# The scan of a two-layer diffusion step: five edits to the recurrence of the RWKV-7 layer

## Chip, cores and metric

One Trainium2 chip, one core of it. Counted is the device time of one launch in microseconds; the smaller the better.

## The reference

One step of a two-layer backbone over 512 latent tokens and 128 context tokens (D = 1024, inner width E = 2048): a Hyena layer (input projection, short and long convolutions, output projection), then a bidirectional RWKV-7 layer. The change is in the second layer's recurrence alone. Each of 32 heads has a 64 x 64 state S, run forward and backward over the tokens:

```python
def step(S, inp):                       # per head; w decay, a, b, k, v, r of token t
    r_t, w_t, k_t, v_t, a_t, b_t = inp
    sa = jnp.einsum("bhvk,bhk->bhv", S, a_t)
    S = S * w_t[:, :, None, :] + sa[..., :, None] * b_t[..., None, :] + v_t[..., :, None] * k_t[..., None, :]
    return S, jnp.einsum("bhvk,bhk->bhv", S, r_t)
o_f, s_f = _wkv7_scan(r_h, decay_h[0], k_dir[0], v_h, -kk, kk * iclr_h[0], s0_f, False)
o_b, s_b = _wkv7_scan(r_h, decay_h[1], k_dir[1], v_h, -kk, kk * iclr_h[1], s0_b, True)
```

Everything is float32. Outputs are the two token streams and the context's last states in both directions.

## The kernel before

The kernel runs in stages, one after the other: start-up, the input projection of the Hyena layer, its convolutions, the projections of the second layer (middle), the recurrence (`rwkv_scan`, from about 1709 to 2660 us of the profile) and the last projection. The change touches `rwkv_scan` and three constant tables.

`rwkv_scan` takes the heads in 16 pairs (two heads fill the 128 partitions, one in each half) and the 640 tokens in ten chunks of 64 (eight latent, two context). Inside a chunk the recurrence is solved by matrices of 64 x 64 per head, chunk and direction. For a pair there are four groups of pieces, each named by a short word; a word with a star is the step that takes the piece's result out of PSUM:

- preparation: `lora` (two low-rank projections, ScalarE's sigmoids), `scan` (running sums of the decay rates inside a chunk, on VectorE), `exps` (three exponentials a direction on ScalarE), `b0`, `ka`, `kd`, `tilde`, `ar` (keys and gains), the bonus;
- main: scores `sb` and `sk` (masked by sb*, sk*), the transposes `V`, `tb`, `tk`, `CT`, and the inverse of a triangular matrix in six levels: F starts as I + C on the lowest level, and for each of five levels `M1` (VectorE masks F), `T` (F transposed by TensorE, T* masks it into M2T), `Y` = C times M1 (Y* masks), `Z` = M2T times Y (Z* adds it to F). Then `Q`, F under the two causal masks;
- chain: eight steps n of the state, each `W` (right side from the state and the values), W* (ScalarE), `U` (Q times W), U* (ScalarE), `S` (update in PSUM), S* (VectorE scales it by the chunk's decay and adds the decayed old state `Sd`, which GpSimd makes). Then `O`, the outputs, and `fin`, the last states;
- afterwards: `center`, `sums`, `rstd`, `wider`, `spread`, `out`: the group norm and the gate.

The order of all this is written out by hand, once: the list `ORDER` holds the pieces of one round with the lag of each, every engine walks through it and does its own pieces in that order (`walk`), and semaphores make each wait for what it needs. So no engine passes a piece of its own that still waits. In a round four pairs are in work: one is prepared, one is in its main part, one in its chain, one in its norm. The pieces with scores and transposes share two pairs of PSUM banks (`ring`): a piece waits until the piece two before it has been taken, by VectorE or ScalarE as `TAKER` says.

TensorE works on 64 x 64 tiles of its array: `mm` with 64 rows and 64 columns uses one of four tiles (row half x column half), and a float32 matmul is two instructions. Pieces whose chunks lie in both halves of the list `CHUNK` use all four tiles in turn; `CT`, `U` and half of the chain use two. In every piece the two heads write the same PSUM bank, in different partitions.

## Time and profile before

| | |
|---|---|
| median of 3 runs | 2837.83 us (2827.73 to 2838.91) |
| profiled execution, span | 2824.4 us |
| TensorE busy | 2554.6 us, 90% |
| VectorE busy | 1799.1 us, 64% |
| ScalarE busy | 658.0 us, 23% |
| GpSimd busy | 442.8 us, 16% |

All durations below come from the profiled execution; the shares of the span are averages over stages of different kinds. How to read the rows: an instruction has its line, engine, operation, the tiles that it writes and reads, its shape and its duration; several of one kind in a row are merged (x40). PE is TensorE, PEld its weight loads, DVE VectorE, ACT ScalarE, POOL GpSimd. Lines 105 to 119 are small helpers that every matmul, VectorE and ScalarE operation goes through, so the tiles tell what an operation is: e_bn is the buffer of C, F and the scores with r, e_Yi is Y, e_M is M1, e_bt and e_kt are the transposed keys, e_CT is C transposed, e_kn holds the other scores.
### The profile page before, as it was taken

The page shows a single profiled execution, that of the slowest core. Times are in us where ns is not written, and L with a number is a line of the kernel's source. Part 1 is how long each engine was busy: PE and PEld are TensorE (multiplying, and loading weights), DVE is VectorE, ACT ScalarE, POOL GpSimd, SP SyncE. Part 2 cuts the span into 40 slices and gives each one's busy share as a digit, 9 for nine tenths or more (in the row PEclk, how much of TensorE's full clock was granted, in tenths as well). Part 3 has the DMA queues.
Part 4 walks back from the last instruction along what each step waited for, and adds up shares of the span by engine and source line. Part 5 has one row for each costly group of instructions (what it writes and reads, how often), then busy time and mean ns, then how long its engine had stood idle before and what let it go on. Part 6 is the DMA issues. An engine that isn't in the chain of part 4 may idle for free. (4 is left out here: it accounts for less than half of the span.)

```text
span 2824.4 us, 72603 instructions
## 1 busy us (share of the span) xinstructions
PE 2554.6 (90%) x33002; PEld 1738.7 (62%) x33002; DVE 1799.1 (64%) x2772; ACT 658.0 (23%) x1202; POOL 442.8 (16%) x548
## 2 busy tenths in 40 slices
PE   6999999989999689999999994788888889988699
PEld 2777777634454343467777773677777777777443
DVE  4656565578999802355544445889998989897101
ACT  3101000112111102210000114445545544552100
POOL 2444444300000001000000000112211211111100
PEclk8999999989999899999999996899999999999699
DMA  5232323511322065323233221011111111110351
GB/s 208 81 109 92 103 94 106 200 45 47 103 75 66 10 229 192 112 88 119 99 121 121 99 81 59 20 42 32 46 36 37 38 40 42 31 45 17 111 196 52
DMA packets 180393, 243.12 MB, mean 86 GB/s; under 512 B 22472, under 2 KB 127256, under 8 KB 178933
## 3 DMA queue, kind: packets, MB, share of 16 engines
q1 hardware_dynamic: 167890, 194.97, 21.4%
q0 software_dynamic: 11552, 43.27, 3.8%
q8 instruction: 259, 4.24, 0.6%
q14 instruction: 48, 0.39, 0.0%
q10 hardware_dynamic: 644, 0.24, 0.0%
HBM read 184.95 MB, written 53.49 MB: 84 GB/s over the span
## 5 line engine op out<-in xcount | busy, mean ns | idle before, releaser
L2030 POOL TENSOR_SCALAR e_Sd<-e_S,e_pcd 128x64 f32<-128x64 f32 x256 | 165.4, 662 | 773.8 <-DVE e_S L108 310.9
L105 PE MATMUL ps<-hT_sum,hS 128*128 128x320 f32 x768 | 217.1, 433 | 0.0
L105 PEld LDWEIGHTS ps<-hT_sum,hS 128*128 128x128 f32 x768 | 143.8, 190 | 55.6
L105 PE MATMUL ps<-m_w,m_y 128*128 128x320 f32 (+1 forms) x496 | 166.4, 491 | 0.0
L105 PE MATMUL ps<-hT,hw 128*128 128x320 f32 x512 | 150.9, 439 | 9.0 <-DVE hT L113 9.0
L105 PE MATMUL ps<-f_w,f_y 128*128 128x512 f32 x320 | 141.1, 604 | 10.5 <-DMA f_y<-scratch_y_d 9.7
L105 PEld LDWEIGHTS ps<-m_w,m_y 128*128 128x128 f32 x496 | 94.6, 193 | 63.7 <-issue 36.3
L105 PEld LDWEIGHTS ps<-hT,hw 128*128 128x128 f32 x512 | 98.9, 193 | 50.4 <-issue 11.0
L1251 POOL DMA_DIRECT2D scratch_rkvz_d<-m_w x64 | 34.6, 541 | 559.6 <-DVE m_w L116 438.2
L105 PEld LDWEIGHTS ps<-f_w,f_y 128*128 128x128 f32 x320 | 61.7, 194 | 89.5 <-issue 77.8
L105 PE MATMUL ps<-m_o,m_y 128*128 128x320 f32 (+2 forms) x416 | 114.8, 433 | 0.0
L462 POOL TENSOR_TENSOR hS<-hw 128x512 f32<-128x512 f32 x64 | 82.7, 1293 | 182.4 <-PE ps L105 182.4
L105 PE MATMUL ps<-hsd,conv_room 128*128 128x512 f32 x224 | 100.3, 594 | 4.5 <-DVE hsd L116 4.2
L105 PE MATMUL ps<-conv_room 128*128 128x512 f32 x224 | 100.6, 596 | 0.0
L105 PE MATMUL ps<-tab,e_bn 64*64 64x64 f32 x3840 | 94.7, 228 | 6.6 <-issue 3.6
L105 PEld LDWEIGHTS ps<-m_o,m_y 128*128 128x128 f32 x416 | 78.0, 190 | 34.1 <-issue 3.8
L119 ACT ACTIVATE m_w<-ps 128x320 f32<-128x320 f32 (+1 forms) x34 | 15.9, 468 | 339.9 <-PE ps L105 339.9
L108 DVE SCALAR_TENSOR_TENSOR hcv<-hpad,col,hcv 128x641 f32<-128x641 f32 x96 | 90.6, 943 | 2.3
L105 PEld LDWEIGHTS ps<-tab,e_bn 64*64 64x64 f32 x3840 | 81.5, 140 | 14.3 <-DVE e_bn L116 7.2
L105 PE MATMUL ps<-conv_room,X 128*128 128x256 f32 x256 | 63.3, 404 | 28.9 <-DVE X L116 28.9
L108 DVE SCALAR_TENSOR_TENSOR hpad<-ps,col,hu 128x192 f32<-128x192 f32 (+2 forms) x112 | 41.2, 405 | 69.0 <-PE ps L105 68.9
L105 PE MATMUL ps<-e_Yi,e_M2T 64*64 64x64 f32 x3200 | 71.8, 232 | 13.8 <-issue 7.0
(317 smaller groups left out, 5595.1 us busy)
## 6 DMA issues: line engine op xcount, KB each, us to landing
hw<-in_hy_w_in SPq DMA_DIRECT2D x64, 512.0 KB, 5.1
scratch_rkvz_d<-m_w POOLq DMA_DIRECT2D x64, 320.0 KB, 2.7
m_room<-in_ada_w SPq DMA_DIRECT2D x24, 512.0 KB, 6.4
scratch_vx_d<-hot POOLq DMA_DIRECT2D x32, 320.0 KB, 5.2
conv_room<-scratch_vx_d SPq DMA_DIRECT2D x8, 1280.0 KB, 9.1
aw<-in_ada_w SPq DMA_DIRECT2D x8, 1024.0 KB, 17.7
f_w<-in_rw_w_o SPq DMA_DIRECT2D x32, 256.0 KB, 3.9
m_x<-in_rw_w_k SPq DMA_DIRECT2D x6, 1024.0 KB, 5.6
```

The lines of the kernel that those rows point to most:

```text
L105: return nc.tensor.matmul(out, lhsT, rhs, start=first, stop=last)
L108: return nc.vector.scalar_tensor_tensor(out=out, in0=in0, scalar=scalar, in1=in1, op0=op0, op1=op1)
L119: return nc.scalar.activation(out, in_, f, **kw)
L462: po_.did(nc.gpsimd.tensor_tensor(S[n][:, :, :], p, q, op), ("S", g, n))
L1251: po.dma_start(A["rkvz_d"][BIG.index(b), u * P:(u + 1) * P, :], rout[m % U]).then_inc(s_o[m % U], 16)
L2030: po_.did(nc.gpsimd.tensor_scalar(Sd[:, q, :], S_at[:, n, q, :], pcd[i % 3][:, u:u + 1], None, MUL), ("Sd", i, n))
```

## The change

All in `rwkv_scan`; shapes, loads, stores and the order of what stays are the same.

- *Predicated copies.* sb* writes C by copies under a mask (both directions into one matrix, whose diagonal is set to one once) in place of products with a mask; so the sum of the two directions (`C`) goes. F's first level is one product in place of two operations. Z* copies the new blocks into F under the level's mask in place of adding; so Y needs no mask.
- *Y\* goes to ScalarE*, as a plain copy, and so does the first product of the key bonus (`kr`).
- *F is transposed by five full 128 x 128 transposes* (two chunks by two halves each) in place of 20 tile matmuls.
- *The old state goes through TensorE*: W's piece first adds the state, times the identity, into the bank of the new state; S* then only scales, the two latent chains in one operation. GpSimd's `Sd` goes, and with it its places in `ORDER`.
- *Padded running sums.* The decay rates lie with one zero column per chunk (65 columns), so one running sum, forward or over the reversed view, gives both the sum up to a token and the sum before it; the three operations that made them go, and the exponentials read the padded array.
- *Layout.* The chunks of a pair are kept by head and slot (`slot_of`, `half_of`), and in scores, transposes, Y and Z each row half of the array writes its own PSUM bank; the four tiles take turns in another order.

The core of the diff (of `ORDER` only the places of `Sd` and `C` go and `kr` is added; score masking of sk* and the readers of the new layout are left out):

```diff
+    half_of = lambda h, c: HEADS[h ^ crossed(c)]
+    slot_of = lambda h, c: 2 * (PLACE[c] % 5) + h
+    unit_of = lambda a, h, c: a[half_of(h, c), slot_of(h, c), :]
     RING, WU, SS, WIDE = 2, 4, 5, 6
     U_AT = 4 * C
...
-        sg, ic, e2, lb, kd = two("sg"), two("ic"), two("e2"), two("lb"), two("kd")
+        rb, ic, e2, lb, kd = two("rb"), two("ic"), two("e2"), two("lb"), two("kd")
+        sg = [sb(f"e_sg{d}", [P, NC, C + 1]) for d in range(2)]
+        here_of = lambda d: sg[d][:, :, 1 - d:C + 1 - d]
+        past_of = lambda d: sg[d][:, :, d:C + d]
...
-        bn = sb("e_bn", [P, 3, 2, NC, C])
+        br = [sb(f"e_br{b}", [P, 2, NC, C]) for b in range(2)]
+        C_, F = (sb(f"e_{n}", [P, NC, C]) for n in ("C", "F"))
         kn = [sb(f"e_kn{b}", [P, 2, 2, NC, C]) for b in range(2)]
...
-        TAKER = {"sb": dv_, "sk": dv_, "V": ac_, "tb": ac_, "tk": ac_, "CT": ac_, "T": dv_, "Y": dv_, "Z": dv_, "O": ac_,
+        TAKER = {"sb": dv_, "sk": dv_, "V": ac_, "tb": ac_, "tk": ac_, "CT": ac_, "T": dv_, "Y": ac_, "Z": dv_, "O": ac_,
...
-
-                def decayed(i, n):
-
-                    for s, d, m, c, q in STEPS[n]:
-                        if not (has_state(s, m) and has_next(s, m)):
-                            continue
-                        if n:
-                            wait(dv_, "S", i, n - 1)
-                        else:
-                            wait(ac_, "S0", i)
-                            wait(dv_, "end", i, 1)
-                        u = unit(d, c)
-                        po_.did(nc.gpsimd.tensor_scalar(Sd[:, q, :], S_at[:, n, q, :], pcd[i % 3][:, u:u + 1], None, MUL), ("Sd", i, n))
-                walk({"Sd": decayed})
+                for d in range(2):
...
-                                last = tiles(bank[g][:, n * P:(n + 1) * P], src[d][:, at_chunk(c)], ab[i % 3][:, :, d, at_chunk(c)], g)
+                                for h, hh in enumerate(HEADS):
+                                    last = mm(bank[h][half_of(h, c), n * P:(n + 1) * P], src[d][hh, at_chunk(c)], ab[i % 3][hh, :, d, at_chunk(c)])
...
+                def turn_f(i, lv):
+
+                    wait(dv_, "F", i, lv)
+                    pair_free("T", i, lv)
                     for n in range(5):
-                        for g in range(2):
-                            last = tiles(bank[g][:, at_chunk(n)], lhsT(5 * g + n), rhs(5 * g + n), g)
-                    return last
-
-                def turn_f(i, lv):
-                    wait(dv_, "F", i, lv)
-                    pe_.did(product(pair_free("T", i, lv), lambda p: F[:, p, :], lambda p: eye2), ("T", i, lv))
+                        last = nc.tensor.transpose(flat_pair(("T", i, lv))[:, n * P:(n + 1) * P], F[:, 2 * n:2 * n + 2, :].rearrange("p h t -> p (h t)"), ident)
+                    pe_.did(last, ("T", i, lv))
...
-                    pe_.did(product(pair_free("Y", i, lv), lambda p: CT[:, p, :], lambda p: M1[:, p, :]), ("Y", i, lv))
+                    bank = pair_free("Y", i, lv)
+                    for n in range(5):
+                        for h, a in ((0, 0), (1, 1), (1, 0), (0, 1)):
+                            last = mm(bank[a][HEADS[h], at_chunk(n)], CT[HEADS[a], 2 * n + h, :], M1[HEADS[a], 2 * n + h, :])
+                    pe_.did(last, ("Y", i, lv))
...
+                def old_state(i, n):
+
+                    chains = [x for x in STEPS[n] if has_state(*x[0:3:2]) and has_next(*x[0:3:2])]
+                    for t, (s, d, m, c, q) in enumerate(chains):
+                        tiles(ps[:, SS, at_chunk(q)], eye2, S_at[:, n, q, :], t == 0, False)
 
...
+                    old_state(i, n)
...
+                def take_y(i, lv):
+                    taken(Y[:, :, :], ("Y", i, lv))
...
-                        bias = col_of(A0 + d, j) if q else col_w0(d, j)
-                        ac_.did(act((sg, ic)[q][d][:, half], ps[:, WIDE + d, 0:T // 2], ACT.Sigmoid, bias=bias), ("took", "lora", j, q, h))
+                            if q:
+                                wait(dv_, "k", j - 1, d)
+                            else:
+                                wait(ac_, "exp", j - 1, d)
+                        src, bias = ps[:, WIDE + d, 0:T // 2], col_of(A0 + d, j) if q else col_w0(d, j)
+                        if q:
+                            ac_.did(act(ic[d][:, half], src, ACT.Sigmoid, bias=bias), ("took", "lora", j, q, h))
+                        else:
+                            ac_.did(act(here_of(d)[:, 5 * h:5 * h + 5, :], src.rearrange("p (c n) -> p c n", n=C), ACT.Sigmoid, bias=bias), ("took", "lora", j, q, h))
 
                 def std(s):
...
-                    e1, e3 = ab[j % 3][:, 1, d, :], ab[j % 3][:, 0, d, :]
-                    ac_.did(act(e2[d][:, :], e1, ACT.Exp, scale=DECAY_MAX), ("e2", j, d))
-                    ac_.did(act(e3, e3, ACT.Exp, scale=-DECAY_MAX))
-                    wait(ac_, "e2", j, d)
-                    ac_.did(act(e1, e1, ACT.Exp, scale=-DECAY_MAX), ("exp", j, d))
+                    if j >= 3:
+                        wait(pe_, "O", j - 3)
+                    chunks = lambda x: x.rearrange("p (c t) -> p c t", t=C)
+                    ac_.did(act(chunks(e2[d][:, :]), here_of(d), ACT.Exp, scale=DECAY_MAX), ("e2", j, d))
+                    ac_.did(act(chunks(ab[j % 3][:, 0, d, :]), past_of(d), ACT.Exp, scale=-DECAY_MAX))
+                    ac_.did(act(chunks(ab[j % 3][:, 1, d, :]), here_of(d), ACT.Exp, scale=-DECAY_MAX), ("exp", j, d))
...
+                def key_bonus(j):
+                    wait(dv_, "kd", j, 0)
+                    if j:
+                        wait(dv_, "bonus_in", j - 1)
+                    ac_.did(act(kr[:, :], ic[0][:, :], ACT.Copy, scale=col_of(R_K, j)), ("kr", j))
...
+                def scores_b(i, part):
+                    wait(pe_, "sb", i, part)
+                    for other in B_PARTS[0:B_PARTS.index(part)]:
+                        wait(dv_, "C", i, other)
+                    if i:
+                        wait(pe_, "CT", i - 1)
+                    else:
+                        wait(dv_, "ones")
+                    src = pair_of(("sb", i, part), 4 * P)
+                    if part < 2:
+                        src = src.rearrange("p h (n q t) -> p q h n t", q=2, t=C)
+                        strict, whole = (over(mk[:, part, q, :], 2, 4) for q in range(2))
+                        dv_.did(vec.copy_predicated(heads_of(C_[:, :, :])[:, :, 0:4, :], strict.bitcast(U32), src[:, 0, :, :, :]), ("C", i, part))
+                        dv_.did(tt(heads_of(br[i % 2][:, part, :, :])[:, :, 0:4, :], src[:, 1, :, :, :], whole, MUL), ("took", "sb", i, part))
+                    else:
+                        src = src[:, :, 0:4 * C].rearrange("p h (d q t) -> p q d h t", d=2, q=2)
+                        for d in range(2):
+                            strict = spread_over(mk[:, d, 0, :], 2)
+                            if d:
+                                wait(dv_, "C", i, 2, 0)
+                            dv_.did(vec.copy_predicated(C_[:, 8:NC, :], strict.bitcast(U32), src[:, 0, d, :, :]), ("C", i, 2, 0) if d == 0 else ("C", i, 2))
+                        whole = mk[:, :, 1, :].rearrange("p d (o n) -> p d o n", o=1).to_broadcast([P, 2, 2, C])
+                        dv_.did(tt(br[i % 2][:, :, 8:NC, :], src[:, 1, :, :, :], whole, MUL), ("took", "sb", i, part))
...
-                def both_ways(i):
...
                     for part in range(3):
-                        wait(dv_, "took", "sb", i, part)
-                    dv_.did(tt(C_, C_, F, ADD), ("C", i))
...
-                    dv_.did(tt(F, C_, spread_over(between[:, 0, :], NC), MUL), ("F-", i))
-                    wait(dv_, "F-", i)
-                    dv_.did(tt(F, F, spread_over(eye2, NC), ADD), ("F", i, 1))
+                        wait(dv_, "C", i, part)
+                    if i:
+                        wait(dv_, "Q", i - 1)
+                    dv_.did(tt(F[:, :, :], C_[:, :, :], spread_over(between[:, 0, :], NC), MUL), ("F", i, 1))
...
-                    src = pair_of(("Z", i, lv), 5 * C).rearrange("p g (c n) -> p g c n", n=C)
-                    dv_.did(tt(grouped(F), grouped(F), src, ADD), ("took", "Z", i, lv))
+                    src = pair_of(("Z", i, lv), 5 * C).rearrange("p h (n t) -> p h n t", t=C)
+                    dv_.did(vec.copy_predicated(heads_of(F[:, :, :]), over(between[:, lv, :], 2, 5).bitcast(U32), src), ("took", "Z", i, lv))
...
-                    wait(po_, "Sd", i, n)
+                    if n == 0:
+                        for d in range(2):
+                            wait(dv_, "end", i, d)
+                    keep = pcd[i % 3][:, n:2 * NC - 2 - n:2 * NC - 3 - 2 * n].rearrange("p (q o) -> p q o", o=1).to_broadcast([P, 2, C])
+                    src = ps[:, SS, 0:2 * C].rearrange("p (q n) -> p q n", q=2)
+                    dv_.did(tt(S_at[:, n + 1, 0:2, :], src, keep, MUL), ("S", i, n))
                     for s, d, m, c, q in STEPS[n]:
-                        src, keep = ps[:, SS, at_chunk(q)], pcd[i % 3][:, unit(d, c):unit(d, c) + 1]
-                        dst = Sfin[:, d, :] if (s, m) == ("p", 1) else S_at[:, n + 1, q, :]
-                        if has_state(s, m):
-                            dv_.did(stt(dst, src, keep, Sd[:, q, :], MUL, ADD), ("S", i, n))
-                        else:
-                            dv_.did(ts(dst, src, keep, None, MUL), ("S", i, n))
+                        if s == "p":
+                            dst = Sfin[:, d, :] if m == 1 else S_at[:, n + 1, q, :]
+                            dv_.did(ts(dst, ps[:, SS, at_chunk(q)], pcd[i % 3][:, unit(d, c):unit(d, c) + 1], None, MUL), ("S", i, n))
 
                 def scan(j, d):
...
-                    dv_.did(vec.tensor_tensor_scan(e1, chunk, sg[d][:, :], 0.0, MUL, ADD), ("cum", j, d))
-                    wait(dv_, "cum", j, d)
-                    if d == 0:
-                        dv_.did(tt(e3, e1, sg[d][:, :], SUB), ("c", j, d))
-                    else:
-                        tot = chunks(e1)[:, :, C - 1:C].to_broadcast([P, NC, C])
-                        dv_.did(tt(chunks(e3), tot, chunks(e1), SUB), ("left", j))
-                        wait(dv_, "left", j)
-                        dv_.did(tt(e1, e3, sg[d][:, :], ADD), ("c", j, d))
+                    sums = sg[d][:, :, :].rearrange("p c t -> p (c t)")
+                    sums = sums[:, ::-1] if d else sums
+                    dv_.did(vec.tensor_tensor_scan(sums, chunk, sums, 0.0, MUL, ADD), ("c", j, d))
...
-                    if d == 0:
-                        if j:
-                            wait(dv_, "bonus_in", j - 1)
-                        dv_.did(ts(kr[:, :], ic[d][:, :], col_of(R_K, j), None, MUL), ("kr", j, d))
-                    else:
-                        wait(dv_, "kr", j, 0)
+                    if d == 1:
...
-    put("between", np.concatenate([((row >> (l + 1)) == (c >> (l + 1))) & ((row >> l) != (c >> l)) for l in levels], 1).astype(f))
+    put("between", np.concatenate([((row >> (l + 1)) == (c >> (l + 1))) & ((row >> l) != (c >> l)) | (row == c) & (l == 0) for l in levels], 1).astype(f))
```

## Rows read from the trace of the kernel before

**Rows 1.** Busy time by stretch: us; PE, PEld, DVE, ACT, POOL; clock, DMA, GB/s.

```profile
2176.70:2232.30 55.60, 48.77 (x1704) 41.67 (x1696) 49.82 (x85) 26.65 (x54) 11.70 (x16) 0.97 0.14 39
...
2563.50:2612.10 48.60, 39.37 (x1613) 35.52 (x1614) 32.16 (x60) 12.96 (x32) 6.81 (x16) 1.00 0.06 19
2612.10:2660.00 47.90, 33.91 (x634) 28.54 (x633) 9.73 (x30) 8.66 (x25) 7.09 (x14) 0.62 0.06 17
```

**Rows 2.** Waits of TensorE, 1854.4 to 2612.9: us in total, times, longest.

```profile
PE ps L105 <- DVE e_M2T L116: 22.1, 13, 1.9
PE ps L105 <- DVE e_S L112: 12.4, 15, 1.2
PE ps L105 <- DVE e_kn L116: 10.5, 22, 1.0
```

**Rows 3.** VectorE groups by line, 1854.4 to 2612.9: busy, mean ns, idle.

```profile
L116 DVE TENSOR_TENSOR e_Yi<-ps,tab 128x640 f32<-128x640 f32 x70 | 57.1, 816 | 3.6 <-PE ps L105 3.3
...
L108 DVE SCALAR_TENSOR_TENSOR e_S<-ps,e_pcd,e_Sd 128x64 f32<-128x64 f32 x196 | 46.2, 277 | 25.2 <-PE ps L105 24.8
L2432 DVE TENSOR_TENSOR_SCAN e_ab<-tab,e_sg 128x640 f32<-128x640 f32 x26 | 38.6, 1485 | 0.0
...
L116 DVE TENSOR_TENSOR e_kn<-ps,tab 128x256 f32<-128x256 f32 x28 | 10.5, 417 | 0.0
...
L112 DVE TENSOR_SCALAR e_kr<-e_ic,col 128x640 f32<-128x640 f32 x13 | 7.2, 553 | 0.5
```

**Rows 4.** ScalarE groups by line, 1700 to 2660.

```profile
L119 ACT ACTIVATE e_CT<-ps 128x640 f32<-128x640 f32 x16 | 11.4, 714 | 0.9 <-PE ps L105 0.9
```

**Rows 5.** Timeline of TensorE in one round: start us, us, instruction.

```profile
2187.62 1.33 PE L105 MATMUL ps<-tab,e_bn 64*64 64x64 f32 x40
...
2202.13 0.77 PE L105 MATMUL ps<-tab,e_bn 64*64 64x64 f32 x40
2202.84 0.76 PE L2224 MATMUL ps<-tab,e_e 128*128 128x128 f32 x5
2203.53 0.39 PE L105 MATMUL ps<-e_V,e_kn 64*64 64x64 f32 x6
...
2205.71 0.81 PE L105 MATMUL ps<-e_Yi,e_M2T 64*64 64x64 f32 x40
2206.34 0.51 PE L105 MATMUL ps<-e_W,e_Q 64*64 64x64 f32 x10
...
2214.66 0.52 PE L105 MATMUL ps<-e_W,e_Q 64*64 64x64 f32 x12
```

**Rows 6.** Timeline of VectorE in the same round.

```profile
2186.04 0.82 DVE L116 TENSOR_TENSOR e_bn<-e_bn 128x640 f32<-128x640 f32 x1
...
2209.55 0.47 DVE L108 SCALAR_TENSOR_TENSOR e_S<-ps,e_pcd,e_Sd 128x64 f32<-128x64 f32 x2
```

**Rows 7.** Timeline of ScalarE in the same round.

```profile
2202.20 1.28 ACT L119 ACT_TABLE_LOAD   x1
2203.50 0.74 ACT L119 ACTIVATE e_e<-e_ab 128x640 f32<-128x640 f32 x1
2204.14 1.35 ACT L119 ACTIVATE e_ab<-e_ab 128x640 f32<-128x640 f32 x2
...
2210.98 0.92 ACT L119 ACTIVATE e_ic<-e_ic,e_omka,col 128x640 f32<-128x640 f32 x1 [0.31 <-DVE e_sg L116]
2211.80 0.31 ACT L119 ACTIVATE e_W<-ps 128x192 f32<-128x192 f32 x1
```

**Rows 8.** Clock: two projections of four matmuls; busy time by stretch.

```profile
2181.56 1.44 PE L105 MATMUL ps<-wlo,e_w 64*128 64x320 f32 x4
...
2186.13 0.81 PE L105 MATMUL ps<-wlo,e_w 64*128 64x320 f32 x4 [0.35 <-ACT e_sg L119]
...
2185.00:2230.50 45.50, 38.67 (x1480) 33.22 (x1472) 44.33 (x75) 22.25 (x47) 11.70 (x16) 1.00 0.16 45
...
2426.80:2444.80 18.00, 14.54 (x536) 13.56 (x532) 16.92 (x29) 6.61 (x13) 3.25 (x3) 0.81 0.20 58
```

151 lines of the change are left out of this document (76 added, 75 removed), and 27 rows, old and new, of the table ORDER.

## The prediction

> **What bounds the kernel now.** Read the busy time by stretch first [rows 1]. A round of the scan (from the mask step Q of one head pair to that of the next; 2176.70 to 2232.30 is one) lasts 55.60 us, with 49.82 us of VectorE, 48.77 us of TensorE and 26.65 us of ScalarE: two engines are nearly full, and VectorE, which the change relieves, is the fuller by a little. The next row is a check that the kernel makes by itself: the last round with scores (2563.50 to 2612.10) prepares no further pair, so VectorE has 32.16 us in it, ScalarE 12.96 us and TensorE 39.37 us. It still lasts 48.60 us. 17.7 us less of VectorE and 9.4 us less of TensorE bought 7.0 us; what was bought stays below what TensorE alone lost, so VectorE's load by itself is not shown to be the bound. Last, what TensorE waits for [rows 2]: the three largest waits on VectorE are 45.0 us in the 14 rounds of that stretch, 3.2 us a round. No relief of VectorE gives back more than about that while TensorE's own work stays.
>
> **VectorE: what goes.** Per round, from the groups by line [rows 3]: five masked copies of Y at 816 ns go to ScalarE (4.1 us). The sixteen state updates and two final ones (14 of them of the form that takes 277 ns) become seven of 128 columns over both latent chains and four of 64. The 128-column form lies between 277 ns (64 columns) and 417 ns (256 columns from PSUM); taken as 300 ns, near the first, 2.1 + 1.1 = 3.2 us stands for 5.0, so 1.8 us go. The running sums lose three operations of the 640-column kind (2.5 us; I price these at Y's 816 ns), the matrix C its sum and F one of its two steps (1.6 us), the key bonus 553 ns. That is 10.5 us by the records; neighbours overlap by some 0.08 us, 18 instructions are fewer, so about 9 us: 50 becomes 41. The sum over 650 padded columns instead of 640 takes 1485 x 650/640 = 1508 ns, +0.05 us; one of the two runs over a reversed view, which no row shows, and I price it the same.
>
> **VectorE: what is new.** The predicated copies (five of 640 columns, two of 512, two of 128: 4480 columns a round) stand in places where a two-input operation stood. No row has one. Below lies 553 ns for 640 columns (a one-input operation), above 1485 ns (the running sum). I take 816 ns: it reads two streams and writes one, as the operation that it replaces. The ends are -1.8 us and +4.7 us a round. The split of the last score part adds one small instruction (0.3 us).
>
> **ScalarE.** It gets the five copies of Y, in the form that takes 714 ns for C's transpose [rows 4], and the key bonus, a 640-column operation with a per-partition scale of at most 0.92 us [rows 7]: 4.5 us on 26.65. It has the time. Its order is the question, below. The wait among the three exponentials and the clearing of the pads (once, on GpSimd, before anything needs them) are nothing. GpSimd loses the decayed states; VectorE's list of waits has no wait on it, so that gives nothing by itself. No DMA is moved.
>
> **TensorE.** Two things are added, and both lie on the engine in whose order every step stands. (a) The old state goes into the state's PSUM bank: 16 tiles x 2 heads x 2 instructions = 64 a round, in front of W. A piece that uses two of the four array tiles, as C's transpose does, issues 40 in 1.33 us less one instruction's 0.22, so 28 ns each [rows 5]: 1.8 us. In steps 2 to 5 (36 of the 64) W itself uses the other two tiles, so part may lie beside it: 0.8 us below, 1.8 above, 1.3 taken. (b) F's transpose becomes five of 128x128. The old batch of 40 lies 0.71 us before the next piece, where that is another shape, and a Z batch 0.63 before one of its own shape. Five full transposes take 0.69 us to the next start, and the way into and out of the shape costs what the first pair of numbers differs by: 0.14 us x 5 = 0.7 us. Together +2.0 us (1.5 to 2.6). The five Y and Z batches only change the order of the four tiles; I price that at nothing, since four tiles are used in any case. If neighbours in a row of the array then took turns, each batch would go at C's pace, +0.5 us, 5 us a round; no row shows that order.
>
> The regrouping gives each half of the array rows a PSUM bank of its own. In the rows of before both halves share a bank, and C's transpose runs 28 ns an instruction on two tiles, while Z's four tiles take 0.63/40 = 16 ns [rows 5]: tiles that share a bank already run side by side. The Trainium skill (TensorEngine Tiling (Array Packing), section Gotcha 1: PSUM Pressure) has it that different row tiles cannot access one PSUM bank at a time. By that rule the regrouping would speed up every batch; the trace does not agree, and I give it no chance.
>
> **What comes back.** Go through the shown round. C's sum is done at 2186.86 [rows 6], its transpose starts only at 2187.62, behind other pieces of TensorE [rows 5], so the shorter C and F are hidden there and bring nothing. V waits for VectorE's sk* (the kn of [rows 2]), which stands behind the running sums; these shrink by half, so most of that wait (10.5/14 = 0.75 us) goes: -0.7. Of the waits on the state updates (12.4/14 = 0.9) those behind C and F halve: -0.4. Of the wait on M2T (22.1/14 = 1.6) 0.7 goes, because TensorE comes later there by what was added. Small waits on M and Y: -0.4. Sum -2.2.
>
> **Where a new wait stands.** From U* of step 4 to W* of step 6 ScalarE has now, in order: a table load, three exponentials, W*, U*, tk*, three exponentials, the key gain, W* (2202.20 to 2212.11) [rows 7]. New in the queue are Y* after each group of exponentials and the key bonus in front of W* of step 6. With TensorE's additions before it the queue opens at about 2202.45; the first Y* is over at 2202.45 + 1.28 + 2.0 + 0.6 = 2206.3, so Z, which started at 2205.71 [rows 5], starts at about 2206.4. VectorE then joins, spreads, chooses M1 and only after it updates the state, at 2209.6, as now (2209.55 [rows 6]); its M2T ends at 2213.1. Only then comes the key direction (0.8), the bonus on ScalarE (0.85), W* (0.33), and U of step 6 starts at 2215.1 in place of 2214.66 [rows 5]: +0.5 us. Behind that U wait S, T, Y, W and all later pieces of TensorE.
>
> **Sum.** +2.0 - 2.2 + 0.5 = +0.3 us a round, over 15 rounds +4.5 us. The first rounds, where the same waits are long and no state chain runs, give about -3 us. The last chain alone (2612.10 to 2660.00, clock 0.62 [rows 1]) gets the old-state tiles at the slow clock, +2 to +3, and seven shorter updates, -1.4: +1. Total +2.5 us on the profiled execution's 2824.4 us: 2826.9. The median of the three runs, 2837.83, lies 13.4 us above that span; I carry this over: **2840 us**, no change. 0.5% is 14 us, about what a measurement of this kernel can tell from no change.
>
> **The rivals.** (1) *VectorE does set the pace* (for it: 44.33 of 45.50 us busy from 2185.00 to 2230.50 [rows 8]; against: the last round). Then its three waits go whole and TensorE's additions stay at their lower end: -3.2 + 1.5 = -1.7 a round, -26 - 2: 2810 us. Chance 0.22. A deeper case, where TensorE then runs without gaps, ends at its 48.8 + 2 = 51 us a round: -4.8 x 15 - 2 = -74, 2764 us; 0.06. (2) *ScalarE takes the place of VectorE* (slower): the copies and the bonus queue behind the exponentials, TensorE stands at Z and U, and the returns are eaten by waits on ScalarE. It decides once the queue from U* of step 4 to W* of step 6, 9.9 us now, with 2.3 us of new work and the round trips to VectorE, is longer than the 11.1 us that TensorE takes over the same pieces; by the walk it is close to that. Price +2.0 + 0.5 = +2.5 a round, +37 - 2: 2873 us; 0.22. (3) *The predicated copy is dear*, at the running sum's price: each join grows by 0.67 us, and three of five stand on the path to the next state or to Q: +2.0 + 0.3 a round, +34 - 2: 2870 us; 0.07. (4) *The clock falls more often.* In some rounds it also falls in the middle, where TensorE waits for M2T (0.81 over 2426.80 to 2444.80) [rows 8]. Four matmuls that take 0.81 us at the upper level take 1.44 at the lower [rows 8]; with the pieces around them a fall costs some 1.5 us, and in eight more rounds 12 us: 2852 us; 0.06. The Trainium skill (TensorE: Matmul & The Clock Gate, section Part 4: PE-mode transpose) says that a transpose does not count as activity for the clock in the way a matmul does; by that rule moving five batches a round to transposes speaks for this case. In the shown round five transposes run at 2202.84 [rows 5] in a stretch at full clock [rows 8], so the trace does not show it.
>
> **Chances and range.** Within 0.5% 0.37 (this forecast); faster 0.28; slower 0.35. 2800 to 2890 leaves out the deeper case and the ends of the dear ones; the predicated copy's bound and the tile order's reach past 2880 only together with a lost return.
>
> **What would show it.** VectorE near 41 us a round; predicated copies of 640 columns near 816 ns; TensorE's busy time a round within 2 us of now, with fewer waits on VectorE before V and new ones on ScalarE before Z and U around the exponentials. Wrong if a round falls below 53 us (VectorE was the bound), if Y or Z batches take over 1 us (tile order), if the copies come near 1.5 us, or if the clock of a round sinks below 0.9.

## The result, and the profile after

The changed kernel takes 2817.69 us (median of 8 runs, 2811.73 to 2826.28), the kernel before 2831.83 us beside it (median of 8, 2827.73 to 2838.91): ratio 0.9943, 95% interval 0.9925 to 0.9961, 14 us or 0.57% faster. In a second comparison the ratio was 0.9954 (0.9937 to 0.9971).

Where the 14 us lie. The first rows are VectorE's mask steps Q of the changed kernel, whose last two numbers are the first and the last start, and the 13 steady rounds, from the second Q to the fifteenth (us; busy time of PE, PEld, DVE, ACT, POOL; clock, DMA share, GB/s).

```profile
L116 DVE TENSOR_TENSOR e_Q<-e_F,tab x32: 817/822/826, 1791.8 to 2609.2; 128x640 f32<-128x640 f32 x32
...
1845.30:2558.70 713.40, 631.07 (x20373) 540.58 (x20373) 533.43 (x884) 392.07 (x768) 0.00 (x0) 0.96 0.13 37
```

The same rows of the kernel before:

```profile
L116 DVE TENSOR_TENSOR e_Q<-e_bn,tab x32: 818/823/825, 1797.1 to 2612.9; 128x640 f32<-128x640 f32 x32
...
1848.40:2563.50 715.10, 628.04 (x21816) 541.78 (x21816) 646.34 (x1106) 344.00 (x688) 138.33 (x208) 0.96 0.13 38
```

The first Q comes 5.3 us earlier; the 13 rounds take 713.40 us for 715.10; from the last Q to the end of the span it is 209.3 us for 211.5. That is a span of 2818.5 us for 2824.4, 5.9 us, not the 14 of the medians. A second execution of each closes the difference: the changed kernel's 13 rounds took 710.6 us there, those of the kernel before 720.3 (row under the run `e5_before_again`), the first Q came at 1791.4 us and 1799.0 us. The mean of the two pairs is -6.4 us up to the first Q, -5.7 us over the 13 rounds (-0.44 a round), -2.3 us at the end and +1.6 us in the first and the last round of the scan: -12.8 us.

VectorE did what was forecast: 533.43/13 = 41.0 us a round for 646.34/13 = 49.7. Its main groups in the 13 rounds and one (count | busy, mean ns | idle, answering to [rows 3]):

```profile
L2453 DVE COPY_PREDICATED e_F<-tab,ps 128x640 f32<-128x640 uint32 x70 | 61.6, 880 | 65.8 <-PE ps L105 65.8
...
L2481 DVE TENSOR_TENSOR_SCAN e_sg<-tab,e_sg 128x650 f32<-128x650 f32 x26 | 39.0, 1502 | 0.0
...
L116 DVE TENSOR_TENSOR e_S<-ps,e_pcd 128x128 f32<-128x128 f32 x98 | 28.3, 289 | 96.4 <-PE ps L105 95.7
```

A predicated copy of 640 columns takes 880 ns, a running sum over 650 columns 1502 ns (the mean holds forward and reversed views), a state update of both chains 289 ns. ScalarE's copy of Y takes 699 ns.

What TensorE waits for in the 13 rounds (us in total, times, longest), answering to [rows 2]:

```profile
PE ps L105 <- issue: 24.5, 27, 1.5
PE ps L105 <- DVE e_M2T L116: 19.7, 13, 1.5
PE ps L105 <- ACT e_W L119: 12.0, 25, 0.7
PE ps L105 <- ACT e_osq L119: 7.2, 13, 0.6
PE ps L105 <- DVE e_S L112: 6.8, 12, 0.7
...
PE ps L105 <- DVE e_kn L116: 0.5, 3, 0.2
```

The waits on VectorE fell from 51.3 us (its seven lines in the same view of before: M2T 22.1, states 11.3 and 3.9, scores 8.7, M 2.5, Y 2.2, the rest 0.6) to 27.0 us, those on ScalarE rose from 6.3 to 27.4 us. Read the line "issue" with them: TensorE stands still there, but no other engine is the releaser. It turned out to be the key to the case.

One place of the shown kind, TensorE in a round of the changed kernel (start us, us, instruction; the bracket is the idle time before it), answering to [rows 5]:

```profile
2203.54 0.75 PE L2097 MATMUL ps<-tab,e_F 128*128 128x128 f32 x5
2204.82 0.56 PE L105 MATMUL ps<-e_S,tab 64*64 64x64 f32 x12 [0.53 <-DVE e_S L112]
...
2207.84 0.81 PE L105 MATMUL ps<-tab,e_kd 64*64 64x64 f32 x40 [1.52 <-DVE e_M2T L116]
2208.47 0.76 PE L105 MATMUL ps<-e_Yi,e_M2T 64*64 64x64 f32 x40
2209.91 0.56 PE L105 MATMUL ps<-e_W,e_Q 64*64 64x64 f32 x12 [0.67 <-ACT e_W L119]
```

and VectorE in the same stretch, answering to [rows 6]:

```profile
2204.68 0.82 DVE L116 TENSOR_TENSOR e_rb<-e_kk,e_ic 128x640 f32<-128x640 f32 x1
...
2205.49 0.82 DVE L108 SCALAR_TENSOR_TENSOR e_ab<-e_kk,e_ab 128x640 f32<-128x640 f32 x1
2206.23 0.82 DVE L116 TENSOR_TENSOR e_ab<-e_r,e_ab 128x640 f32<-128x640 f32 x1
2206.97 0.82 DVE L116 TENSOR_TENSOR e_M2T<-ps,tab 128x640 f32<-128x640 f32 x1
```

T of level 3 is done at 2204.3, but VectorE first makes the key rate (2204.68) and two long products of the preparation, and takes T only at 2206.97. TensorE waits 1.52 us for it, in every round. VectorE has 8.7 us less to do and the wait is nearly as long as before (19.7 us in 13 rounds for 22.1), since the order has not changed. 2 us later U of step 6 waits 0.67 us for W*, behind the key gain and the key bonus on ScalarE: the new wait that the prediction placed there.

### The profile page after: what moved, and what is told of

It reads as the page before. It is cut to its first block and busy times, and to the rows that moved or that the text cites. A ratio compares the mean times of both kernels' runs of the same rounds, so it can differ in the third digit from the quotient of the medians.

```text
span 2818.5 us, 68514 instructions
## 1 busy us (share of the span) xinstructions
PE 2562.1 (91%) x31226; PEld 1737.8 (62%) x31226; DVE 1659.5 (59%) x2501; ACT 716.7 (25%) x1298; POOL 281.2 (10%) x294
## 3 DMA queue, kind: packets, MB, share of 16 engines
q1 hardware_dynamic: 167890, 194.97, 22.1%
## 5 line engine op out<-in xcount | busy, mean ns | idle before, releaser
L2453 DVE COPY_PREDICATED e_F<-tab,ps 128x640 f32<-128x640 uint32 x80 | 70.4, 880 | 77.4 <-PE ps L105 77.4
L116 DVE TENSOR_TENSOR e_S<-ps,e_pcd 128x128 f32<-128x128 f32 x112 | 32.4, 289 | 121.8 <-PE ps L105 121.1
L119 ACT ACTIVATE m_w<-ps 128x320 f32<-128x320 f32 (+1 forms) x34 | 15.9, 469 | 339.9 <-PE ps L105 339.9
L119 ACT ACTIVATE X<-ps 128x1024 f32<-128x1024 f32 x40 | 41.0, 1024 | 180.3 <-PE ps L105 180.3
L105 PE MATMUL ps<-e_W,e_Q 64*64 64x64 f32 x1280 | 69.5, 238 | 17.6 <-ACT e_W L119 16.4
```

The lines of the kernel that those rows point to most:

```text
L105: return nc.tensor.matmul(out, lhsT, rhs, start=first, stop=last)
L116: return nc.vector.tensor_tensor(out, a, b, op)
L119: return nc.scalar.activation(out, in_, f, **kw)
L2453: dv_.did(vec.copy_predicated(heads_of(F[:, :, :]), over(between[:, lv, :], 2, 5).bitcast(U32), src), ("took", "Z", i, lv))
```

## The experiments

All times are compared by their ratio to the kernel before on the same chip. Rounds means the 13 steady rounds of the profiled execution; busy is TensorE's busy time in them; pairs are weight load and matmul of TensorE in them, by the counts in the busy time by stretch; the waits are sums over the lines of TensorE's waits in that stretch, in us. Clock is the granted clock over the whole span, the mean of all runs of that kernel in the comparison (of the kernel before: of its groups of runs).

| run | ratio (95%) | rounds, us | busy | pairs | on VectorE | on ScalarE | issue | clock |
|---|---|---|---|---|---|---|---|---|
| before | 1 | 715.1 | 628.0 | 21816 | 51.3 | 6.3 | 25.7 | 0.951 to 0.953 |
| `e5_before_again` | one run | 720.3 | 632.7 | 21807 | 53.0 | 5.8 | 25.2 | 0.948 |
| changed | 0.9943 (0.9925 to 0.9961) | 713.4 | 631.1 | 20373 | 27.0 | 27.4 | 24.5 | 0.956 |
| `e1_changed_again` | 0.9954 (0.9937 to 0.9971) | 710.6 | 631.9 | 20373 | 27.5 | 26.4 | 21.4 | 0.955 |
| `e2_y_on_vector` | 0.9962 (0.9949 to 0.9975) | 711.7 | 632.1 | 20372 | 29.6 | 19.7 | 26.5 | 0.955 |
| `e3_state_on_gpsimd` | 0.9935 (0.9916 to 0.9953) | 699.9 | 619.2 | 19541 | 40.1 | 21.8 | 17.0 | 0.953 |
| `e4_f_by_tiles` | 1.0037 (1.0023 to 1.0052) | 733.5 | 639.0 | 22648 | 15.4 | 29.4 | 45.9 | 0.955 |
| `e6_order` | 0.9973 (0.9960 to 0.9985) | 723.3 | 647.3 | 20373 | 0.9 | 46.3 | 25.8 | 0.951 |
| `e7_old_state_merged` | 0.9921 (0.9906 to 0.9936) | 708.0 | 630.6 | 19905 | 29.9 | 25.3 | 20.3 | 0.957 |
| `e8_old_state_split` | 1.0037 (1.0024 to 1.0050) | 734.0 | 656.0 | 21205 | 20.4 | 29.3 | 25.5 | 0.955 |
| `e9_order_two` | 0.9886 (0.9869 to 0.9902) | 694.6 | 628.0 | 20373 | 10.8 | 21.0 | 30.6 | 0.959 |
| `e10_order_two_merged` | 0.9882 (0.9864 to 0.9900) | 696.7 | 631.4 | 19905 | 20.1 | 18.9 | 22.7 | 0.957 |
| `e11_before_padded_sums` | 0.9977 (0.9961 to 0.9994) | 716.7 | 637.5 | 21815 | 38.2 | 4.8 | 33.1 | 0.951 |
| `e12_before_order_two` | 0.9976 (0.9961 to 0.9991) | 715.3 | 627.2 | 21815 | 35.2 | 5.5 | 43.3 | 0.957 |

TensorE's busy time and its waits add up to the rounds within 5 us in every run (changed: 631.1 + 27.0 + 27.4 + 24.5 = 710.0 of 713.4), so the difference of two runs can be read as busy time plus waits.

One thing in this table was not tested and is not in the prediction's sum: the granted clock. In the four groups of 16 or 17 runs of the kernel before, a run with 0.001 more of it is 1.3 to 2.3 us shorter (the slope of a line through each group). On one chip the changed kernel has 0.9554 for 0.9528: with that difference go 3 to 6 of the 13 us between the two kernels there. Which of the two brings the other is not shown, since a kernel with other waits also gets another clock; a difference of a few us between runs of unlike clock is therefore not proof of what was edited.

### The changed kernel and the kernel before, once more

> The changed kernel once more, for a second profile beside the runs of this call. Two readings of the 14 us between the medians stand against each other. (A) The gain lies outside the steady rounds: the first profiles show the 13 steady rounds of the scan at 715.1 us before and 713.4 after, the start of the scan 5.3 us shorter, the end 2.2 us shorter. Then this profile has its 13 rounds at 712 to 717 us and the first product of Q at about 1792 us. (B) The gain lies in the rounds and the first profile of the kernel before was an unusually quick execution. Then the 13 rounds here are at 713 or less and a second profile of the kernel before shows 720 or more. Time 2812 to 2826 us by both.

> The kernel before once more, for a second profile. If the 13 us between the medians lie in the steady rounds (reading B of the run with the changed kernel, whose second profile has 13 rounds in 710.6 us), the first profile, with 715.1, was a quick execution, and this one has 717 to 722 us. If they lie at the edges of the scan (reading A), the 13 rounds are at 712 to 716 again and the first product of Q comes at 1797 us or later.

The second profiles gave 710.6 and 720.3 us for the 13 rounds. The row of the kernel before, in its second execution:

```profile
1852.10:2572.40 720.30, 632.72 (x21807) 547.11 (x21811) 646.62 (x1105) 343.34 (x688) 138.43 (x208) 0.94 0.13 37
```

So the expectation that the gain lies at the edges alone (A) falls: the kernel before varies by 5 us between two executions of the same rounds, the changed one by 3, and the first pair was the closest of the four. Of those 5 us 4.7 are TensorE's own busy time (632.72 for 628.04), at a granted clock of 0.94 for 0.96; the waits are the same (84.0 and 83.3). About half of the gain is in the rounds, half in the start of the scan.

### Part undone: Y back on VectorE

```diff
-                    taken(Y[:, :, :], ("Y", i, lv))     # ScalarE's copy
...
+                    dv_.did(vec.tensor_copy(heads_of(Y[:, :, :]), src), ("took", "Y", i, lv))
```

> The changed kernel, but Y goes out of PSUM by a plain copy on VectorE, as before the change by an operation there; all else as changed. VectorE gets five copies of 0.55 to 0.82 us a round back (2.8 to 4.1 us), ScalarE loses five of 0.70 us. Theory walk (TensorE's own work and its waits at fixed places of the order set the pace): the waits on ScalarE, 27.4 us in 13 rounds after against 6.3 before, fall to about half, -0.8 us a round; some of the waits on VectorE come back, +0.3; 7 us less than the changed kernel, about 2810 us (2802 to 2818). Theory load (VectorE's load sets the pace): 2.8 us a round or more come back, at least 2832 us, some 14 us or more above the changed kernel.

VectorE has 579.94/13 = 44.6 us a round in place of 41.0, ScalarE 27.1 in place of 30.1, and the time is that of the changed kernel (0.9962 beside 0.9954, 711.7 us beside 710.6). The waits on ScalarE fell by 6.7 us in 13 rounds, those on VectorE rose by 2.1 and "issue" by 5.1: the sum is the same, as if the time that is won at one place were handed to the next. 3.6 us of VectorE a round are worth nothing here; the first rival, that VectorE sets the pace of the rounds, falls here.

### Part undone: the decayed state back on GpSimd

```diff
-                    old_state(i, n)
+                        po_.did(nc.gpsimd.tensor_scalar(Sd[:, q, :], S_at[:, n, q, :], pcd[...], None, MUL), ("Sd", i, n))
...
-                    dv_.did(tt(S_at[:, n + 1, 0:2, :], src, keep, MUL), ("S", i, n))
+                            dv_.did(stt(dst, src, keep, Sd[:, q, :], MUL, ADD), ("S", i, n))
```

> The changed kernel with one part undone: GpSimd makes the decayed old state again and VectorE adds it, one operation per chain; TensorE's 64 tile matmuls for the old state go. Theory walk: those 64 take 1.66 us a round from start to start in the changed kernel's trace, and they lie ahead of W on the engine that all wait for; VectorE's update is 0.2 us later at the two or three steps of a round where TensorE waits for it, +0.5. Sum -1.2 us a round, -17 us: about 2801 us (2792 to 2810). Theory load: VectorE gets about 1.8 us a round back and the time rises to 2826 to 2840 us. If the 64 lie beside other work: no difference, 2814 to 2821.

0.9935 beside 0.9954: by the medians 5 us less than the changed kernel, with intervals that overlap. TensorE's busy time in the rounds falls by 12.7 us (619.18 for 631.88), the waits on VectorE rise by 12.6 (M2T 24.7, the scores 6.0, the states 9.4), but those on ScalarE and "issue" fall by 4.6 and 4.4: the 13 rounds are 10.7 us shorter, 0.8 a round. Outside them part of it is lost again (its first Q comes 3.3 us later). So the old state on TensorE costs about 0.8 us in a steady round; whether it is a loss over the whole kernel, the overlapping intervals do not tell.

### Part undone: F by tiles

```diff
-                        last = nc.tensor.transpose(flat_pair(("T", i, lv))[:, n * P:(n + 1) * P], F[...], ident)
+                        for h, a in ((0, 0), (1, 1), (1, 0), (0, 1)):
+                            last = mm(bank[a][HEADS[h], at_chunk(n)], F[HEADS[a], 2 * n + h, :], eye2[HEADS[a]])
```

> The changed kernel with F transposed by 20 tile matmuls (40 instructions) again, in place of five transposes of the full array. My prediction priced the full transposes at +0.7 us a round: by that step the time falls by 10 us, to about 2808. The changed kernel's trace has the batch at 0.695 us from start to start of the next piece, a tile batch at 0.632 in the middle of the same shape: by that -0.3 us a round, -5 us, 2813. If the batch is hidden behind waits: 2815 to 2820.

Nothing of the kind: 1.0037, 24 us slower than the changed kernel (0.9954 beside it), and slower than the kernel before. Most of the price is not in the batch but in the waits that have no releaser:

```profile
PE ps L105 <- issue: 44.7, 63, 1.5
PE ps L105 <- ACT e_W L119: 16.6, 22, 1.9
PE ps L105 <- DVE e_M2T L116: 11.6, 10, 1.5
```

"issue" (with 1.2 us on another line) rises from 21.4 to 45.9 us, and the rounds from 710.6 to 733.5: 24.5 and 22.9 us. The rest nearly cancels: TensorE's busy time rises by 7.1 us (a tile batch of F takes 0.78 us on average from its first start to the next piece without idle time, 50.4 us for 65; five full transposes 0.71), the waits on ScalarE by 3.0, those on VectorE fall by 12.1. The granted clock is the same (0.955). What such a gap is can be seen at one of them. TensorE (timeline; the Z batch of 40 is broken in the middle):

```profile
1970.68 1.10 PE L105 MATMUL ps<-e_ab,e_kd 64*64 64x128 f32 x32
...
1971.89 0.29 PE L105 MATMUL ps<-e_Yi,e_M2T 64*64 64x64 f32 x4
1973.13 0.73 PE L105 MATMUL ps<-e_Yi,e_M2T 64*64 64x64 f32 x33 [0.95 <-issue]
```

and the DMA queues in the 1.2 us before the gap (queue, kind: packets, MB, share):

```profile
q8 instruction: 1, 0.02, 4.9%
```

One packet of the queue "instruction" landed, from 1970.77 to 1971.70 by its record; none is in the stretch of the gap itself. These packets are TensorE's program. The kernel before has 171 of them in its 13 rounds (2.80 MB, 16 KB each) for 21816 pairs: 2 x 21816/171 = 255 instructions in each; the changed kernel has 159 for 20373, F by tiles 178 for 22648.

```profile
q8 instruction: 171, 2.80, 1.6%
```

Laid beside the packets' records, every "issue" gap of these rounds ends 1.19 to 1.65 us after the end of a packet: all 508 in the fourteen traces. By chance about one in nine would, since a packet ends every 4 us or so. No two packets start closer than 3.22 us (a tenth of the distances is below 3.44 to 3.53 us, by trace), and ten in a row never came faster than 3.66 us each (F by tiles). A packet is 128 pairs: 26 ns a pair at the closest, 29 ns over ten packets. A batch on four tiles uses 16 ns a pair [rows 5], so it needs instructions that came in earlier. In the gaps the awaited packet started 3.9 to 4.6 us (median of each trace) behind the one before it, so the gaps are not simply packets at their closest distance; what decides when a packet is sent for, no run here shows. The Trainium skill (Advanced Engine Details and Errata, section Sequencer and Instruction Queues, ISA Cache) has instructions held in lines of 16 KB, 256 instructions; the trace agrees (255).

### Old states in fewer and in more pairs

```diff
-                        tiles(ps[:, SS, at_chunk(q)], eye2, S_at[:, n, q, :], t == 0, False)
+                        tiles(ps[:, SS, 0:w], eye2, S_at[:, n, 0:len(chains), :].rearrange("p q t -> p (q t)"), True, False)   # merged
+                        for f in range(2):                                                                                     # split
+                            at = slice(q * C + f * C // 2, q * C + (f + 1) * C // 2)
+                            tiles(ps[:, SS, at], eye2, S_at[:, n, q, f * C // 2:(f + 1) * C // 2], t == 0 and f == 0, False)
```

> The changed kernel, but the old states of all chains of a step go through TensorE in one matmul per head of 128 or 192 columns in place of one of 64 per chain: the same columns through the array, 28 instruction pairs a round in place of 64. Theory instruction supply: the medians of the kernels so far lie on a line, 1503 pairs a round 2809.9 us, 1567 pairs 2815.4, 1678 pairs 2828.6, 1742 pairs 2839.5, 0.124 us for each pair; 36 fewer are 4.5 us less, 2811 us (2807 to 2814). Theory array time: no difference, 2815 to 2818.

> The changed kernel, but each old state goes through TensorE in two halves of 32 columns: the same columns through the array, 128 instruction pairs a round in place of 64. Theory instruction supply: 64 more pairs at 0.124 us are 8 us, 2824 us (2820 to 2829), and the waits of TensorE without a named releaser rise by 4 us or more in 13 rounds. Theory array time: no difference, 2815 to 2818.

Merged: 0.9921, 6 to 9 us less than the changed kernel (0.9943 and 0.9954); its interval overlaps the first one's and just misses the second's. Its time is inside the range of instruction supply, but "issue" falls only a little (20.3 us for 21.4 and 24.5). Split: 1.0037, 25 us more by the ratios, three times what instruction supply expected, and "issue" rises by 1.0 to 4.1 us (25.5): TensorE's busy time rises by 24.1 us, and the rounds by 23.4. So neither theory had the split run right. The piece itself shows it. A piece of the old states in the changed kernel, and one in the split one:

```profile
2235.56 0.42 PE L105 MATMUL ps<-e_S,tab 64*64 64x64 f32 x8
```

```profile
2158.21 0.89 PE L105 MATMUL ps<-e_S,tab 64*64 64x32 f32 x24 [0.53 <-DVE e_S L112]
```

8 instructions of 64 columns span 0.42 us, less one record's 0.22: 0.20/7 = 28 ns from start to start. 24 of 32 columns: 0.67/23 = 29 ns. For 32 and 64 columns the price goes by the pair and not by its columns; on two of the four tiles it is paid in the piece, on TensorE's path. From the first start of the old states to what follows them it is 1.66 us a round for 64 pairs, 3.29 for 128, and 1.01 for the 28 of 128 or 192 columns: 64 pairs more are 1.6 us a round. The Trainium skill (TensorE: Matmul & The Clock Gate, section LDWEIGHTS (loading the stationary operand)) has the load of the stationary operand take its columns divided by 1.2 in ns. An estimate from that page: 53 ns for 64 columns, and 27 a pair if two tiles load side by side; the trace's 28 and 29 come near it. That the 28 ns are the weight load is not shown, since no run changes the stationary columns. The packets do not make them: on four tiles 40 pairs in a row run at 16 ns [rows 5].

### The order

Not code, but the pieces of each engine in the part of the round that was moved ("-" the changed kernel, "+" the two orders):

```diff
-VectorE: spread*, M1 3, S* 5, b0, ar, T* 3, kd, Z* 3, b0, M1 4, S* 6, T* 4, kd, Z* 4
-ScalarE: exps, Y* 3, ka, kr, W* 6, tk*, U* 6, ka, Y* 4, W* 7, U* 7;  oc before osq
+VectorE: M1 3, S* 5, T* 3, spread*, b0, ar, kd, Z* 3, b0, M1 4, S* 6, T* 4, kd, Z* 4      (first order)
+ScalarE: exps, Y* 3, W* 6, ka, kr, tk*, U* 6, ka, Y* 4, W* 7, U* 7;  osq before oc
+VectorE: M1 3, S* 5, T* 3, spread*, b0, ar, Z* 3, b0, M1 4, S* 6, T* 4, kd, Z* 4, kd      (second order)
+ScalarE: exps, Y* 3, W* 6, tk*, U* 6, ka, ka, Y* 4, W* 7, U* 7, kr;  oc before osq
```

> The changed kernel in another order, no instruction more or less: VectorE takes T of level 3 (M2T) before the key gains b0 and ar of the first direction, ScalarE takes W of step 6 before the key gain, the second spread of VectorE stands behind the update of the state, and ScalarE squares the centred output before it copies it. Theory walk: the waits of TensorE at these places (per round 1.51 us for M2T, 0.67 and 0.3 for W, 0.55 for the squares, 0.5 for the state; 45 us in 13 rounds) go, and about 2 us a round come back: 2785 us (2775 to 2795). Theory instruction supply (TensorE gets its instructions in packets of 16 KB, 256 of them, not closer than 3.3 us; 1567 pairs of weight load and matmul a round): a denser stream turns part of what is won into waits without a named releaser, which rise from 21 to 24 us in 13 rounds to 35 or more; 2795 to 2805 us. Theory load: no difference, 2812 to 2820.

The named waits went (M2T from 19.7 to 0, the state from 6.8 to 0.2), the time rose to 0.9973:

```profile
PE ps L105 <- ACT e_U L119: 31.0, 25, 2.7
PE ps L105 <- issue: 25.2, 31, 1.9
PE ps L105 <- ACT e_oc L119: 6.7, 12, 0.6
```

31.0 us of a new wait for U of step 6: on ScalarE its copy stood behind the key gain, the key bonus and the transposed keys. TensorE in one round:

```profile
2212.38 0.56 PE L105 MATMUL ps<-e_V,e_kt 64*64 64x64 f32 x10 [1.05 <-issue]
2214.15 0.45 PE L105 MATMUL ps<-e_V,e_kn 64*64 64x64 f32 x8 [1.22 <-ACT e_U L119]
...
2215.03 1.33 PE L2081 MATMUL ps<-tab,e_F 128*128 128x128 f32 x5
```

and ScalarE:

```profile
2210.18 0.92 ACT L119 ACTIVATE e_ic<-e_ic,e_omka,col 128x640 f32<-128x640 f32 x1
2212.46 0.83 ACT L119 ACTIVATE e_kr<-e_ic,col 128x640 f32<-128x640 f32 x1 [1.36 <-DVE e_ic L116]
2213.20 0.68 ACT L119 ACTIVATE e_kt<-ps 128x640 f32<-128x640 f32 x1
2213.78 0.32 ACT L119 ACTIVATE e_U<-ps 128x192 f32<-128x192 f32 x1
```

The key bonus waits until 2212.46 for VectorE, and U, done at 2211.2, is taken only at 2213.78. Behind two gaps of 1.05 and 1.22 us the full transposes take 1.33 us in place of 0.75: the clock has fallen to its lower level (the granted clock is 0.50 from 2215 to 2217 us); over these rounds it is 0.93, 0.96 in the changed kernel. That, and not the sum of the waits, is why the rounds are longer: the waits are 73.0 us (75.3 in `e1_changed_again`), TensorE's busy time is 647.3 us (631.9), 15.4 us more, where the rounds are 12.7 us longer. Squaring first only made the next reader of the same banks late (oc, 6.7 us for 7.2). So this run tests its own order and not the theory, and the second order takes U* along:

> The changed kernel in a second order, no instruction more or less. In the first order (time 2825.5 beside 2833.2 of the kernel before) the waits for M2T, W and the state went, and a wait for U of step 6, 2.4 us a round, came: U's copy on ScalarE stood behind the key gain and the key bonus. Here W, the transposed keys and U of step 6 all stand ahead of the key gain, the key directions on VectorE stand behind T of level 4 and behind Z of level 4, the key bonus behind U of step 7; the squares are where they were. Theory walk: the waits for M2T, W and the state (39 us in 13 rounds) go without a new one: about 2 us a round less than the changed kernel, 0.982 to 0.988 of the kernel before, some 2790 us. Theory packets (TensorE's instructions come in packets of 256 at least 3.3 us apart): a part comes back as waits without a named releaser, above 30 us in 13 rounds in place of 21 to 24: 0.988 to 0.993.

```profile
PE ps L105 <- issue: 30.0, 38, 2.5
PE ps L105 <- DVE e_M L116: 10.0, 17, 1.4
PE ps L105 <- ACT e_osq L119: 7.2, 13, 0.6
```

0.9886: 2796.28 us, 18 us less than the changed kernel by the ratios and 33 less than the kernel before; the fastest version of this study together with the next. Of the waits 34.5 us went (M2T 19.7, the state 6.8, W 8.0 of 12.0) and 18.0 came back (M 10.0, issue 6.1, Y 1.9); TensorE's busy time is 3.1 us shorter, the rounds are 18.8 us shorter. It lies in the range of the packets' theory, at its lower end. The granted clock over the span is the highest of the table, 0.959; by the slopes above 6 to 10 of the 18 us go with it, and no run separates the two.

> The second order and the merged old states together: 36 instruction pairs a round fewer at 26 us per thousand (0.026 us each), all on the path, 0.9 us a round. Theory pairs: 8 to 13 us less than the second order alone. If the second order opened gaps that hide them: no difference to it.

0.9882, the same time. The 36 pairs that were worth 6 to 9 us above are worth nothing here: "issue" falls from 30.6 to 22.7 and the wait for M rises from 10.0 to 15.9. Why VectorE's M is late there I did not follow up.

### VectorE's relief alone, and the order alone, on the kernel before

```diff
-                    dv_.did(vec.tensor_tensor_scan(e1, chunk, sg[d][:, :], 0.0, MUL, ADD), ("cum", j, d))
...
+                    dv_.did(vec.tensor_tensor_scan(sums, chunk, sums, 0.0, MUL, ADD), ("c", j, d))
```

> The kernel before with one part of the change alone: the padded running sums, three VectorE operations of 640 columns a round fewer (2.5 us), TensorE's stream untouched. Theory load (VectorE, 44 of 45.5 us busy, sets the pace): 1.5 to 2.5 us a round, 0.987 to 0.992 of the kernel before. Theory walk, by my prediction's step: the wait of V for the masked scores behind the sums (8.8 us in 13 rounds) goes and the start of the scan is 3 to 6 us shorter: -0.6 us a round, 0.995 to 0.997. Theory pairs (only the instruction pairs of TensorE count in the rounds): the wait for the scores goes but comes back elsewhere; the start alone is shorter: 0.997 to 0.999.

```profile
PE ps L105 <- issue: 33.1, 46, 1.7
PE ps L105 <- DVE e_M2T L116: 20.6, 13, 1.9
PE ps L105 <- DVE e_S L112: 7.4, 9, 1.2
PE ps L105 <- DVE e_kn L116: 4.7, 16, 0.3
```

0.9977, 6.5 us. VectorE has 617.96/13 = 47.5 us a round for 49.7. The wait for the scores halves as the prediction's step had it (8.7 to 4.7), the other waits on VectorE fall too, 13.1 us in all; "issue" rises by 7.4 and the rounds take 716.7 us, between the two executions of the kernel before. But the waits did not all come back: their sum is 76.1 us for 83.3 and 84.0. TensorE's busy time is what rose, to 637.5 us from 628.0 and 632.7, at a granted clock of 0.94 in these rounds. So this one execution does not tell whether the relief would shorten the rounds at an equal clock. What it shows as won is the start: the first Q at 1793.9 us for 1797.1 and 1799.0.

> The kernel before in the second order (T and Y of level 3 taken on VectorE ahead of the long operations of the preparation, W, the transposed keys and U of step 6 ahead of the key gain on ScalarE, the key directions late), none of the change's five edits. It asks whether the order alone would have won what the second order won on the changed kernel (0.9886 against 0.995, 18 us), or whether VectorE's relief made the room. If the order alone does it: 0.992 to 0.995 of the kernel before, the waits for M2T gone. If VectorE's load (55 us of records in a round of 55) leaves no room: the wait for M2T (22 to 23 us in 13 rounds) goes but others on VectorE or for instructions take its place, 0.998 to 1.004.

```profile
PE ps L105 <- issue: 42.9, 57, 2.3
PE ps L105 <- DVE e_Yi L116: 12.4, 24, 1.5
PE ps L105 <- DVE e_kn L116: 9.2, 21, 0.7
```

The second order on the kernel before takes away all 22.1 us for M2T, "issue" rises by 17.6 and the other waits on VectorE by 6.0: the sum of the waits is 84.0 us for 83.3, and the rounds stay at 715.3 us. The 7 us by the ratio go with a granted clock of 0.957 for 0.952. On the changed kernel, with 111 pairs a round fewer, the same order wins 18 us. The trace shows where the removed wait went, to "issue" above all. The pair of kernels does not isolate it, since VectorE also has 8.7 us a round less to do on the changed kernel.

## Why the prediction was right or wrong, step by step

**VectorE's terms held.** 41 us a round were forecast and 41.0 came; the predicated copy was taken as 816 ns and takes 880, 5 x 0.06 = 0.3 us a round more; the reversed running sum costs what the forward one does.

**What comes back held in size, not in effect.** -2.2 us a round of waits on VectorE were forecast, (51.3 - 27.0)/13 = 1.9 went, the scores' wait almost whole; that of M2T did not give its 0.7, since T* keeps its place behind b0 and ar. A wait that goes is not yet time: in e12 the 22.1 us for M2T came back as 17.6 us of "issue" and 6.0 us on VectorE; in e11 7.2 us of waits went, and TensorE's own work took 4.8 to 9.5 us more at a lower clock.

**The step that failed is TensorE's term, "Together +2.0 us", and in it (b), +0.7 for F's five full transposes.** TensorE's busy time rose by 0.2 us a round (631.07 for 628.04 in 13 rounds), 0.1 by the means of two executions of each kernel. (b) was priced from start to start, 0.69 us and the way into the shape, against 0.63 for a tile batch. Undone alone, that part costs 24 us, 1.8 us in each of the 13 rounds, with the other sign: 0.5 is TensorE's own time (a tile batch of F takes 0.78 us on average), the rest waits, since five batches a round need 40 pairs in place of 5. The rows were in reach: in the view of [rows 2] the largest line is

```profile
PE ps L105 <- issue: 29.6, 40, 1.9
```

and I left it out since it names no engine. (a), the old states, takes 1.66 us a round from start to start, but undone alone (e3) it gives back 1.0 us a round of TensorE's time and 0.8 us of the round, for 1.3 taken: near the prediction's lower bound of 0.8.

**The new wait** stands where the prediction put it, at U of step 6 (0.67 us for 0.5), but it has company that was not foreseen: the squares behind the copy of the centred output (0.55 us a round) and smaller ones for W and Y; (27.4 - 6.3)/13 = 1.6 us a round for 0.5. The second rival (ScalarE takes VectorE's place) has its mechanism here, and e2 shows that it does not set the time: 6.7 us of these waits go there and the time is the same.

**The sum.** +2.0 - 2.2 + 0.5 was forecast. In the same terms (TensorE's busy time, waits on VectorE, waits on ScalarE) the runs give about 0.1 - 1.9 + 1.6 = -0.2, and -0.44 was measured; the rest is "issue" and the spread of two executions. The undone parts (+0.8 for (a), -1.8 for (b)) hold waits too and cannot be added to this, and I claim no closer account. The start gave -6.4 us for -3: before, VectorE is busy for 36.64 of 42.00 us from 1755 to 1797, and with the padded sums alone (e11) the first Q comes 3.2 to 5.1 us earlier. The end gave -2.3 for +1; its cause was not tried.

**The base.** The forecast started from the median of 2837.83 us of three runs; eight runs gave 2831.83. 6 of the 22 us between 2840 and 2817.7 are that.

The first rival's number, 2810 us, came nearest by luck: its reason, that VectorE sets the pace, is refuted by e2 (e11, at a lower clock, does not decide it). The rivals of a dear copy and of a clock that falls more often did not occur: 880 ns, and 0.956 for 0.951 to 0.953 over the span. That the clock would rise, with which 3 to 6 us go, stood nowhere in the sum.

## What to carry to other kernels

When TensorE runs hundreds of small tile matmuls, count its instructions by stage, and read the idle time that no engine releases as a term of the sum: a wait removed elsewhere can come back there, as 17.6 of 22.1 us did. A step that puts the same result through fewer, larger instructions can then win more than its own duration tells (F's transposes: 0.5 us a round in their own time, 1.8 in the round). An engine relieved of a sixth of its work leaves a wait nearly as it was (M2T, 19.7 us for 22.1) where the awaited piece keeps its place behind long work in the queue; the relief is used by moving that piece ahead of the work that nobody waits for. And before waits are compared, compare the busy time and the granted clock: one order that removed its waits was 12.7 us longer in the rounds, because TensorE ran slower.

## What the runs showed of the hardware

TensorE's instructions arrive in packets of 16 KB, about 255 of the recorded instructions each, never closer than 3.22 us here and never faster than 3.66 us each over ten; where the engine stood without a releaser, it started again 1.19 to 1.65 us after a packet had landed, in 508 of 508 gaps. In a row, a tile matmul on two tiles costs 28 to 29 ns with 32 or 64 moving columns alike. A copy under a mask of 640 columns from PSUM takes 880 ns, 64 ns more than a product of the same shape.
